# Only the first norm's modulation in the first stage, the other modulation rows during the input projection, and the first expert tiles loaded during the queries

### What is the reference?

```python
def reference(x, c, w_ada, b_ada, ...):
    c_act = jax.nn.silu(c)
    mod = c_act @ w_ada[l] + b_ada[l]                      # 1024 -> 6 * 1024
    shift1, scale1, gate1, shift2, scale2, gate2 = jnp.split(mod[:, None, :], 6, axis=-1)
    h = rms_norm(x, norm_pre_mix[l]) * (1.0 + scale1) + shift1
    proj = h @ w_in[l]                                     # 1024 tokens, 1024 -> 8224
    lru_x, ssd_z, ssd_xbc, ssd_dt, gate_lru, gate_ssd = jnp.split(proj, [...], axis=-1)
    ...                                                    # both mixers, merged; conv + silu of ssd_xbc
    x = x + gate1 * rms_norm(merged @ w_o[l], norm_post_mix[l])
    h = rms_norm(x, norm_pre_ffn[l]) * (1.0 + scale2) + shift2
    y_ffn = peer_ffn(h, peer_wq[l], peer_sub_keys[l], peer_down[l], peer_up[l])
    x = x + gate2 * rms_norm(y_ffn, norm_post_ffn[l])
```

### What does the change do?

The first stage makes only pieces 0 to 3 (shift1, scale1). It turns the first half of the tokens before the second, GpSimd makes the low parts, and the dt weights and the first two weight tiles of the projection are loaded there. The other four vectors (eight pieces) are made during the 24 xbc tiles of the projection, one piece for three tiles: VectorE weights and adds the eight row blocks of `w_ada`, and one TensorE matmul with ones sums over the partitions. The queries load the first two expert tiles at their end and leave both selections of the last head to the down stage. The up stage splits two tiles before it fetches rows.

```diff
 # first stage, TensorE
-                for n in range(FIRST):
+                for n in range(len(PIECES)):
                     piece(n)
-                pe.wait_ge(xn_ready, TB)
                 pe.wait_ge(cols_ready, 3)
                 for n in range(TURNS):
                     turn(n)
-                    if n % 2:
-                        piece(FIRST + n // 2)
 # projection, SyncE
+                def load_ada(n):
+                    i, half = divmod(n, 2)
+                    at = ADA_LATE[i] * D + half * TH
+                    if n:
+                        sp.wait_ge(ada_step, n * KD)
+                    sp.dma_start(ada[:], inp["w_ada"][0, :, at:at + TH].rearrange("(k p) n -> p k n", p=P)
+                                 ).then_inc(ada_loaded, 16)
...
+                for i in range(B_XBC, B_Z):
+                    load(SEGMENTS[1][2])(i, i % 2)
+                    if (i - B_XBC) % 3 == 0:
+                        load_ada((i - B_XBC) // 3)
 # projection, GpSimd, after the xbc tiles
+                pool.wait_ge(late_done, 2)
                 quads(pool, cut, lru)
 # projection, TensorE
-                pairs(pe, B_XBC, B_Z, tile)
+                def spread_ada(n):
+                    pe.wait_ge(ada_step, (n + 1) * KD)
+                    if n == 0:
+                        pe.wait_ge(acs_act, 2)
+                    if n >= 2:
+                        pe.wait_ge(ada_out, n - 1)
+                    pe.matmul(ps_g[:, n % 2, :], ones_, ada_sum[:], start=True, stop=True).then_inc(ada_mm, 1)
+
+                for i in range(B_XBC, B_Z):
+                    if i > B_XBC and (i - B_XBC) % 3 == 0:
+                        spread_ada((i - B_XBC) // 3 - 1)
+                    tile(i, i % 2)
+                spread_ada(2 * len(ADA_LATE) - 1)
+                pe.wait_ge(ada_out, 2 * len(ADA_LATE))
 # projection, VectorE
+                def add_ada(n, k):
+                    if k == 0:
+                        dve.wait_ge(ada_loaded, 16 * (n + 1))
+                    if n and k == 0:
+                        dve.wait_ge(ada_mm, n)
+                    if k == 0:
+                        dve.tensor_scalar(ada_sum[:], ada[:, k, :], c_cols[:, k:k + 1], None, ALU.mult).then_inc(ada_step, 1)
+                    else:
+                        dve.wait_ge(ada_step, n * KD + k)
+                        dve.scalar_tensor_tensor(ada_sum[:], ada[:, k, :], c_cols[:, k:k + 1], ada_sum[:], ALU.mult, ALU.add
+                                                  ).then_inc(ada_step, 1)
+                for i in range(B_XBC, B_Z):
+                    conv(i, i % 2, 1)
+                    n, third = divmod(i - B_XBC, 3)
+                    if n and third == 0:
+                        take_ada(n - 1)
+                    for k in ((), range(KD // 2), range(KD // 2, KD))[third]:
+                        add_ada(n, k)
+                take_ada(2 * len(ADA_LATE) - 1)
...
+                dve.tensor_tensor(gate_rows[:], gate_rows[:], norm_rows[:], ALU.mult).then_inc(late_done, 1)
 # queries, SyncE
                 pairs(sp, 0, HP, load)
+                for n in range(2):
+                    sp.dma_start(keep["down_raw"][:, n], inp["peer_down"][0, n * P:(n + 1) * P, :]
+                                 ).then_inc(keep["down_loaded"][n], 16)
 # queries, VectorE
-                    if h - 1 < EARLY:
-                        choose(h - 1, 1)
-                choose(PH - 1, 0)
+                    choose(h - 1, 1)
 # down stage
-        heads = [(NA, h) for h in range(EARLY, PH)] + block_heads(NA + 1) + block_heads(1) + [
+        heads = [(b, h) for h in range(EARLY, PH) for b in (NA, 0)] + block_heads(NA + 1) + block_heads(1) + [
...
-                load(0)
                 load_scores(0)
-                load(1)
 # up stage, GpSimd
-                for n in range(SETS):
+                cut(0, 0)
+                cut(0, 1)
+                fetch(0)
+                cut(0, 2)
+                cut(0, 3)
+                for n in range(1, SETS):
                     fetch(n)
-                for j in range(GT):
-                    cut(0, j)
```

More of the change, by code:

```diff
@@ L158, in _ @@
             def _(sp):
[L159 to L165, removed]
-                def piece(n):
[L168 to L173, removed]
@@ L175, in _, with load_x @@
-                for n in range(FIRST):
-                    piece(n)
-                    for t in (2 * n, 2 * n + 1):
-                        sp.dma_start(x_in[:, t, :], inp["x"][0, t * P:(t + 1) * P, :]).then_inc(x_loaded[t // 2], 16)
-                for g, (seg, norm) in enumerate(((2, "norm_post_mix"), (5, "norm_post_ffn"))):
+                def load_x(t):
+                    sp.dma_start(x_in[:, t, :], inp["x"][0, t * P:(t + 1) * P, :]).then_inc(x_loaded[t // 2], 16)
+                def piece(n):
+                    i, half = PIECES[n]
+                    at = ADA_EARLY[i] * D + half * TH
+                    sp.dma_start(w_ada[:, n], inp["w_ada"][0, :, at:at + TH].rearrange("(k p) n -> p k n", p=P)
+                                 ).then_inc(ada_loaded[n], 16)
@@ new lines, in _ @@
+                for t in range(TB // 2):
+                    load_x(t)
+                for n in range(len(PIECES)):
+                    piece(n)
+                for t in range(TB // 2, TB):
+                    load_x(t)
+                sp.dma_start(dt_raw[:], inp["w_in"][0, :, COL_DT:COL_DT + SH].rearrange("(k p) n -> p k n", p=P)
+                             ).then_inc(dt_loaded, 16)
+                for i in range(2):
+                    sp.dma_start(keep["w_raw"][:, i], inp["w_in"][0, :, COL_LRU + i * P:COL_LRU + (i + 1) * P]
+                                 .rearrange("(k p) n -> p k n", p=P)).then_inc(keep["w_in_loaded"][i], 16)
@@ L180, in _ @@
+                sp.dma_start(keep["dt_bias"][:], inp["ssd_dt_bias"][0].partition_broadcast(P)).then_inc(late_loaded, 16)
+                for g, seg in enumerate((2, 5)):
                     sp.dma_start(gate_rows[:, g, :], inp["b_ada"][0, seg * D:(seg + 1) * D].partition_broadcast(P)
[L181 to L184, removed]
+                                 ).then_inc(late_loaded, 16)
@@ L186, in _ @@
+                sp.wait_ge(late_loaded, 48)
             @block.gpsimd
@@ L197, in _ @@
                                    pattern=[[1, P]], channel_multiplier=-1).then_inc(consts_ready, 1)
+                for n in range(TURNS):
+                    half, k = divmod(n, KD)
+                    sl = slice(half * TH, (half + 1) * TH)
+                    pool.wait_ge(hi_ready, n + 1)
+                    pool.tensor_tensor(hT[1][:, k, sl], h_full[:, n % 4, :], hT[0][:, k, sl].bitcast(F32), ALU.subtract
+                                       ).then_inc(lo_ready, 1)
+                pool.wait_ge(dt_loaded, 16)
+                pool.tensor_copy(dt_hi[:], dt_raw[:]).then_inc(dt_hi_done, 1)
+                pool.wait_ge(dt_hi_done, 1)
+                pool.tensor_tensor(dt_lo[:], dt_raw[:], dt_hi[:].bitcast(F32), ALU.subtract).then_inc(dt_lo_done, 1)
             @block.scalar
             def _(act):
+                for src, row in vec_parts():
+                    tile = (row >= VEC_TILES[1][0]) + (row >= VEC_TILES[2][0])
+                    at = row - VEC_TILES[tile][0]
+                    act.dma_start(rows[at:at + src.shape[0], tile, :], src).then_inc(vec_loaded, 16)
                 act.wait_ge(consts_ready, 4)
@@ L204, in _, with squares, high @@
                 act.activation(c_cols[:], cols[:, VEC["c"]:VEC["c"] + KD], ACT.Silu).then_inc(c_ready, 1)
[L205 to L211, removed]
-                    act.wait_ge(full_ready, n + 1)
-                    act.copy(hT[0][:, k, half * TH:(half + 1) * TH], h_full[:, n % 2, :]).then_inc(hi_ready, 1)
+                def squares(pair):
+                    act.wait_ge(x_loaded[pair], 32)
+                    for t in (2 * pair, 2 * pair + 1):
+                        act.activation(junk[:], x_in[:, t, :], ACT.Square, accum_out=ssq[:, t:t + 1]).then_inc(ssq_ready, 1)
+                        act.wait_ge(ssq_ready, t + 1)
+                    at = slice(2 * pair, 2 * pair + 2)
+                    act.activation(std[:, at], ssq[:, at], ACT.Sqrt, bias=eps[:], scale=1.0 / D).then_inc(std_ready, 1)
+                def high(n):
+                    half, k = divmod(n, KD)
+                    act.wait_ge(full_ready, n + 1)
+                    act.copy(hT[0][:, k, half * TH:(half + 1) * TH], h_full[:, n % 4, :]).then_inc(hi_ready, 1)
+                squares(0)
+                squares(1)
+                for n in range(4):
+                    high(n)
+                squares(2)
+                for n in range(4, KD):
+                    high(n)
+                squares(3)
+                for n in range(KD, TURNS):
+                    high(n)
             @block.vector
@@ L220, in _, with scale @@
                     dve.tensor_copy(cols[:, row:row + n], ps_a[t % 2][:, 0:n]).then_inc(cols_ready, 1)
```

(142 more changed lines are left out.)

53 lines of the change are left out of this document (19 added, 34 removed).

### What does the profiler show before the change?

The page is one execution under the profiler, slowest core; times in us unless marked ns, Lnnn a source line. Parts: engine busy times, 40 slices in busy tenths (PEclk is TensorE's granted clock), DMA queues, the critical chain, the costliest instruction groups (busy, mean ns, idle before and its releaser), DMA issues. The chain is left out here.

```text
span 4139.5 us, 58970 instructions
## 1 busy us (share of the span) xinstructions
PE 3899.4 (94%) x21728; PEld 3215.5 (78%) x21728; DVE 2544.7 (61%) x4787; ACT 1692.7 (41%) x3248; POOL 1793.9 (43%) x1275
## 2 busy tenths in 40 slices
PE   8899999989899969898999999999969999999998
PEld 4688888856677769888999899999947767777666
DVE  3455411148775326688999899987765555555555
ACT  2123343368422431126777777777512222222222
POOL 0333333359445112133333333345466666666664
PEclk9999999999999989999999999999989999999999
DMA  7222323358566332177888888899999989999997
GB/s 306 53 83 96 99 94 102 106 179 273 165 193 187 102 121 62 46 262 233 267 266 277 257 276 269 275 295 360 360 334 330 329 319 343 330 332 329 325 327 281
DMA packets 639576, 956.53 MB, mean 231 GB/s; under 512 B 198996, under 2 KB 416740, under 8 KB 638436
## 3 DMA queue, kind: packets, MB, share of 16 engines
q1 hardware_dynamic: 319492, 423.09, 31.2%
q0 software_dynamic: 110592, 402.70, 27.7%
q10 hardware_dynamic: 209248, 127.55, 9.9%
HBM read 807.33 MB, written 145.88 MB: 230 GB/s over the span
## 5 line engine op out<-in xcount | busy, mean ns | idle before, releaser
L1909 POOL DMA_INDIRECT down_rows<-in_peer_down_dram,row_ids x384 | 457.0, 1190 | 850.9 <-DVE row_u L2049 761.9
L1930 PE MATMUL p_u<-h2T_hi,downT_hi 128*128 128x320 f32 x2048 | 656.8, 321 | 11.4 <-ACT gelu_out L1980 11.4
L1930 PE MATMUL p_u<-h2T_lo,downT_hi 128*128 128x320 f32 x2048 | 636.8, 311 | 0.0
L1930 PE MATMUL p_u<-h2T_hi,downT_lo 128*128 128x320 f32 x2048 | 636.2, 311 | 0.0
L2049 DVE CUSTOM_DVE_ANT_0 gate_rows<-down_rows,x_tok_rows 128x1024 f32<-128x1024 f32 x384 | 469.2, 1222 | 86.1 <-DMA down_rows<-in_peer_down_dram,row_ids 69.2
L2205 POOL DMA_INDIRECT up_rows<-in_peer_up_dram,row_ids_turned x384 | 417.2, 1086 | 240.8 <-PE p_rows L2368 145.8
L2407 PE MATMUL p_y<-up_hi,coef_hi 128*128 128x512 f32 x1240 | 494.8, 399 | 1.1 <-DVE coef_lo L2302 1.1
L2407 PE MATMUL p_y<-up_lo,coef_hi 128*128 128x512 f32 x1240 | 485.5, 392 | 0.0
L2407 PE MATMUL p_y<-up_hi,coef_lo 128*128 128x512 f32 x1240 | 482.7, 389 | 0.0
L2312 DVE TENSOR_TENSOR y_acc<-p_y,y_acc 128x512 f32<-128x512 f32 x310 | 211.3, 690 | 372.9 <-PE p_y L2407 338.4
L517 PE MATMUL p<-hT_hi,w_hi 128*128 128x512 f32 x1024 | 405.1, 396 | 0.0
(11 more groups left out here) (351 smaller groups left out, 7918.6 us busy)
## 6 DMA issues: line engine op xcount, KB each, us to landing
down_raw<-in_peer_down_dram SPq DMA_DIRECT2D x128, 512.0 KB
up_raw<-in_peer_up_dram SPq DMA_DIRECT2D x128, 512.0 KB
scratch_gu<-gelu_out ACTq DMA_DIRECT2D x128, 320.0 KB
gelu_in<-scratch_gu SPq DMA_DIRECT2D x128, 320.0 KB
weights_in<-scratch_w SPq DMA_DIRECT2D x128, 320.0 KB
w_raw<-in_w_in_dram SPq DMA_DIRECT2D x64, 512.0 KB
w_ada_sb<-in_w_ada_dram SPq DMA_DIRECT2D x12, 2048.0 KB, 14.6
scratch_w<-weights_out ACTq DMA_DIRECT2D x40, 512.0 KB
```

The costliest lines, as they stand in the source:

```text
L1909: pool.indirect_dma_start(out=rows[:, c % RING, :], out_offset=None, in_=inp["peer_down"][0], in_offset=bass.IndirectOffsetOnAxis(ap=row_i ...
L1930: mm = pe.matmul(ps_u[half][:, 0:HD], d[:, n % 3, k, :], h2[h][:, k, half * HD:(half + 1) * HD], start=(j == 0), stop=(j == 3 * KD - 1))
```

### What were the times without the change?

| what | value |
| --- | --- |
| time, median of 3 runs | 4144.43 us (4143.16 to 4147.24) |
| the profiled execution's own time | 4141.22 us |
| its span | 4139.5 us |
| TensorE matmul busy | 3899.4 us (94%) |
| VectorE busy | 2544.7 us (61%) |
| ScalarE busy | 1692.7 us (41%) |
| GpSimd busy | 1793.9 us (43%) |
| mean granted clock | 0.977 |
| span in 40 slices, PE | `8899999989899969898999999999969999999998` |
| span in 40 slices, DVE | `3455411148775326688999899987765555555555` |

### What was predicted before the run?

The prediction took TensorE to set the pace wherever the change touches. First stage -57, projection +107, down start -13 and up stage -6 us gave +31 us: 4175 us, range 4138 to 4207 us.

### What happened to the run time?

The kernel now needs 1.6% more time.

The changed kernel takes 4203.84 us, median of 4 runs (4201.07 to 4240.46), against 4143.8 us (4140.9 to 4147.24): about 60 us slower, a ratio of the medians of 1.0145. The ratio over all runs is 1.0163, 95% interval 1.0115 to 1.0211; it is wide because one of the four runs took 4240.46 us, at a mean granted clock of 0.913 where the other three had 0.965 to 0.967 and took 4201 to 4206 us.

A forecast was written before the change was run, and what follows sets the result against it.

The forecast's parts named there:

- the chain of copy, convolution and four sums: Projection: TensorE's spreading matmul waits for VectorE's last sums, exposed eight times, about 10.1 us each; 107 us lost with extras.
- slow start: Projection: matmuls run slowly after a long pause of TensorE, about 2 us lost per group.
- The matmul (forecast 0.7 us): Projection: the fp32 spreading matmul on TensorE, 0.7 us added per group.
- VectorE had room: Projection: VectorE can take on the weighted sums of the eight late modulation pieces; no size of its own.
- strongest case for the other side: Projection: spread finds sums ready, TensorE never stops for the convolution, only gains remain: 4068 us; chance of faster 0.15.
- First stage, -57 us: First stage: without eight modulation pieces the first dt product moves from 122.5 us to near 65 us, 57 us gained.
- the forecast 65 us: First stage: the time at which the first dt product was expected to start.
- Start of the down products, -13 us: Down stage start: tiles already there and one selection moved away take 13 us off TensorE's 19.3 us wait.
- Up stage, -6 us: Last stage: the 12.0 us wait for the first up split shrinks by about 6 us.
- the forecast 6.4 us: Projection: VectorE's convolution within the chain that stops TensorE, put at 2.23 + 4.14 us.

### Why the prediction had the direction and the loss right, and the sum wrong

The forecast was 4175 us, range 4138 to 4207 us, as -57 + 107 - 13 - 6 = +31 us. Measured: 4203.84 us, +60 us. The median lies inside the range, but the move is almost twice the one forecast.

**The main cause: TensorE stops once per group of three tiles for sums that VectorE makes late.** TensorE's spreading matmul (the one with ones, one for three tiles) stands ahead of a tile that doesn't need it. The prediction said that the chain of copy, convolution and four sums is exposed there eight times, 12.5 us for each of seven groups and 19 us for the last, 107 us together. The mechanism held. In one group, from 209.2 to 254.5 us, TensorE was idle for 9.0 us, with 1.1 us of matmul and 2.5 us of slow start: 12.6 us. Over seven groups it was 87 us, at the last one 20.5 us, 107.6 us in all. That the size came out so near is in part luck. The chain was to expose 10.1 us and exposed 9.0 us, since the first operation of the convolution took 0.81 us in it and not 2.23 us. The matmul (forecast 0.7 us) and the slow start (2 us) were larger than forecast. The forecast terms also add up to 12.8 us, not 12.5 us. With the late rows (the four vectors made during the projection) left out the kernel took 4095.6 us, 108 us less, and the projection 726.0 us, as before the change. With all eight sums of a group ahead of the third tile's convolution, and nothing else changed, it took 4154.0 us, 50 us less. That VectorE had room was also right: with the spreading matmul one tile later and the load of `w_ada` behind the group's weights, the same instructions took 4119.8 us, 84 us less than the changed kernel. So the change is slower by the order of two queues, not by its work. These traces show matmuls and VectorE's instructions going in the order of the program, a wait in front of a tile holding back a tile that was ready. The Trainium skill, in "PSUM — Partial Sum Buffer", section "Engine vs sequencer instructions", says the same: ScalarE, VectorE and GpSimd take their queues strictly in order, and matmuls start and end in program order.

**A second chain that the prediction didn't have.** SyncE holds the next tile's weights back behind a `w_ada` load that waits for the same sums. It cost next to nothing in the first seven groups of the changed kernel, since the split ended about when TensorE needed it. But with the spreading matmul alone moved the kernel took 4211.6 us, no gain: TensorE's wait went from 72.5 us for the sums to 79.4 us for the split. The prediction's strongest case for the other side, 4068 us if the spreading matmul found its sums ready, would have missed for this reason, and for its gains too: without any late rows the kernel took 4095.6 us.

**The slow matmuls after a pause.** The prediction took about 2 us for each pause, from the start of the dt products in the kernel before. Measured: 2.5 us. In the 14 us after a pause the mean granted clock was 0.81, and the first matmuls of the tile follow each other at 0.43 us, the level of 1.2 GHz, then at 0.23 us, that of 2.4 GHz:

```profile
221.00:235.00 14.00, 13.69 (x48) 10.45 (x49) 0.26 (x1) 0.00 (x0) 3.44 (x2) 0.81 0.71 237
235.00:255.00 20.00, 20.00 (x90) 16.57 (x89) 15.21 (x12) 3.48 (x4) 7.98 (x4) 1.00 0.16 53
```

(Windows of the kernel after: stretch, length, busy time of TensorE, weight loads, VectorE, ScalarE, GpSimd, granted clock, DMA share, GB/s.) The Trainium skill, in "TensorE: Matmul & The Clock Gate", section "What's actually happening", has the clock at 1.2 GHz after the array idled and at 2.4 GHz after sustained work; this window agrees with it.

**The steps that failed are two of the three gains, and what the queries take back of the third.**

- *First stage, -57 us; measured -45.6 us.* The step named what holds the first stage, loads and 16 turns at 1.2 us, and assumed that they overlap without a gap. They didn't: TensorE waited 12.0 us for the second half of x, to 61.8 us, though its last part had landed at 36.2 us. ScalarE squared its last pair only after eight high parts (57.3 us), and VectorE scaled it after those. With squares and scaling moved ahead the last pair was squared from 36.1 us on, the first dt product came at 70.1 us instead of 76.9 us, and the kernel took 4195.6 us, 8 us less. The remaining 5 us to the forecast 65 us lie in the start of the turns, which have to wait for the last piece of modulation (44.0 us), and in the stage's end, 2.6 us from GpSimd's last subtraction to the first product; no run takes these apart.
- *Start of the down products, -13 us; measured -12.8 us there.* This term held. But the queries grew by 2.0 us, which had no term. In all six traces with the new queries, which copy and store more scores for the down stage, they take 262.8 to 263.7 us, in the two with the old ones 260.8 and 261.5 us; no run takes apart what in them costs it. From the first down transpose to the up stage's start it took 5.9 us more (1267.2 us instead of 1261.3 us), but this stretch takes 1260.9 to 1267.3 us whatever its code in the eight traces, so these 5.9 us can't be laid to the change.
- *Up stage, -6 us; measured +3.2 us.* The step took the wait for the first split as the one that sets the stage's start. The first product did come 5.2 us earlier in the stage (9.8 us instead of 15.0 us behind its first instruction). But GpSimd then began to fetch rows at 12.8 us instead of 1.7 us, and TensorE waited 7.4 us instead of 0.8 us for VectorE's adds (`y_acc`). Why those adds came late is not shown. In the six traces with this order the start of the stage takes 61.2 us in the mean (56.2 to 63.5 us), against 56.9 and 57.0 us with the old one.

With queries, down stage and up stage as before the change, and the rest changed, the kernel took 4206.4 us: of 19 us of forecast gain 3 to 5 us were there. The sum with the measured terms: -47.0 + 107.6 + 0.7 between projection and queries + 2.0 - 12.8 + 5.9 + 3.2 = +59.6 us.

### What carries over to other kernels?

Work that fills idle time of one engine costs nothing only if no other engine's queue has to wait for it in front of work that is ready: put the consumer's instruction, and every load that waits for the same result, behind all that doesn't need them. When a wait is moved away, work out which one stands next before counting the gain; here moving the matmul alone gave nothing and moving the load as well gave 84 us. A gain at a stage's start counts only as far as the last of the stage's chains moves; for the up stage it was nothing.

### What did the runs show of the hardware that had not been expected?

The first operation of VectorE's convolution (128x1024 fp32) took 2.23 us in a tile of the kernel before (at 337.40 us) and 0.81 to 0.83 us in all 24 xbc tiles of the kernel after. What differs is when it meets GpSimd's subtraction, the second step of the weight split. In the kernel before the subtraction had begun first:

```profile
336.67 2.41 POOL L473 TENSOR_TENSOR w_lo<-w_raw,w_hi 128x1024 fp32r<-128x1024 f32 x1
```

VectorE's operation ended at 339.63 us, 0.55 us behind the subtraction (339.08 us). So it was in all 24 xbc tiles: the operation took 1.62 to 2.63 us, depending on how long the subtraction still ran, and always ended 0.55 us behind it. The subtraction took 2.40 or 2.41 us, the time that it also takes alone.

In the kernel after VectorE begins first. GpSimd's own timeline:

```profile
231.77 2.40 POOL L499 TENSOR_TENSOR w_lo<-w_raw,w_hi 128x1024 fp32r<-128x1024 f32 x1
235.91 1.05 POOL L497 CAST w_hi<-w_raw 128x1024 fp32r<-128x1024 f32 x1 [1.75 <-PE p L545]
237.04 2.94 POOL L499 TENSOR_TENSOR w_lo<-w_raw,w_hi 128x1024 fp32r<-128x1024 f32 x1
```

VectorE's convolution of the same time, behind its first operation (236.91 us, 0.81 us):

```profile
237.76 5.94 DVE L724 SCALAR_TENSOR_TENSOR conv_out<-conv_in,cols,conv_out 128x1024 f32<-128x1024 f32 x3
```

VectorE's first operation was under way and took its usual 0.81 us; the subtraction, begun inside it at 237.04 us, took 2.94 us instead of 2.40 us. VectorE's next operation began inside the subtraction and took 3.30 us instead of 1.28 us, which makes the three together 5.94 us instead of 3.92 us. All 15 meetings of this kernel's convolutions with the subtraction look like this one. So in each of these meetings the operation that began second was the one made longer, by 0.3 to 2.0 us, and VectorE and GpSimd didn't both slow down at once. In the chain that stops TensorE there was no subtraction beside the convolution (none between 205.6 and 231.8 us), which is why it took 4.7 us there and not the forecast 6.4 us.
